# Gathering tokens for expert groups: two groups at a time, one-pass products, high and low parts

### What does this kernel compute?

```python
def _grouped_moe(h, router_w, router_b, w_gate_up, w_down):
    t = h.reshape(bsz * seq, d)
    scores = jax.nn.sigmoid((t @ router_w).astype(jnp.float32))
    biased = scores + router_b.astype(jnp.float32)
    grp_top = lax.top_k(biased.reshape(-1, N_GROUPS, EXPERTS_PER_GROUP), TOP_K)[0]
    grp_sel = jnp.argmax(jnp.sum(grp_top, axis=-1), axis=-1)
    in_grp = (jnp.arange(N_EXPERTS) // EXPERTS_PER_GROUP)[None, :] == grp_sel[:, None]
    _, top_idx = lax.top_k(jnp.where(in_grp, biased, -jnp.inf), TOP_K)
    sel = jnp.take_along_axis(scores, top_idx, axis=-1)
    w = sel / jnp.sum(sel, axis=-1, keepdims=True)
    gates = jnp.sum(jax.nn.one_hot(top_idx, N_EXPERTS, dtype=jnp.float32) * w[..., None], axis=1).astype(t.dtype)
    for e in range(N_EXPERTS):
        gu = t @ w_gate_up[e]
        hid = jax.nn.silu(gu[:, :D_EXPERT]) * gu[:, D_EXPERT:]
        y = y + gates[:, e:e + 1] * (hid @ w_down[e])

# in each layer
h = _rmsnorm(x, norm_g[i, 1]) * (1 + sc2) + sh2
x = x + g2 * _grouped_moe(h, router_w, router_b, moe_w_gate_up[i], moe_w_down[i])
```

### Which lines change?

The normalised tokens are stored a second and third time as fp32r: `xn_high`, copied by ScalarE, and `xn_low`, the difference, taken by VectorE; both lie in `area`, where the retention and gated-MLP buffers are dead. `sel` becomes fp32r and holds two groups, so one product has 256 columns, and each block of `gathered` takes four products (high and low, two token tiles) instead of two. Groups 0 and 1 are gathered at the head of the stage, into four banks instead of two. Groups 2 and 3 are gathered inside group 1, in two halves after granules 16 and 18, with a wait for the first half's modulation ahead of the second. Modulation works on 256 columns and is divided between ScalarE and VectorE in another way; each group still takes its own high and low split. The two inner groups are written out instead of looped on TensorE, ScalarE and VectorE. `h_moe` takes the router's tokens in place of `h_all`. The path for groups with over 128 tokens is fitted to the new layout. The diff, cut:

```diff
@@ -140,8 +140,10 @@
         const = sb("const", [P, 3 * P + 2 * SEQ])
         scratch = sb("scratch", [P, 2, 512])
         mixture = sb("mixture", [P, 2, 512])
-        sel = sb("sel", [P, TT, P])
+        sel = sb("sel", [P, TT, 2, P], F32R)
         sel_t = sb("sel_t", [P, SEQ], F32R)
+        with nc.sbuf_tensor("xn_high", [P, TT, D], F32R) as xn_high, nc.sbuf_tensor("xn_low", [P, TT, D], F32R) as xn_low:
+            pass
         area = sb("area", [P, 8192])
         ones = sb("ones", [P, P])
         mod = sb("mod", [P, 2, 4, KC])
...
@@ -206,7 +208,8 @@
         u_t = xn[:, :, :].rearrange("p t n -> p (t n)").rearrange("p (k n) -> p k n", k=KC)
-        gathered = area[:, 2048:3072].rearrange("p (k n) -> p k n", k=KC)
+        h_moe = area[:, 4096:6144].rearrange("p (k n) -> p k n", k=KC)
+        gathered = area[:, 6144:8192].rearrange("p (k n) -> p k n", k=KC)
         y_high, y_low = h_high[:, :, P:SEQ], h_low[:, :, P:SEQ]
         hid = area[:, 4096:5120].rearrange("p (b n) -> p b n", b=2)
         more_terms = area[:, 5120:6144].rearrange("p (b n) -> p b n", b=2)
...
@@ -521,24 +525,22 @@
             sum_mod(7, 6)
-            def gather_products(bank, done):
-
-                for k in range(KC):
-                    for t in range(TT):
-                        last = pe.matmul(ps[:, bank if k // 4 else 0, (k % 4) * P:(k % 4 + 1) * P], xn[:, t, k * P:(k + 1) * P], sel[:, t, :],
-                                         start=(t == 0), stop=(t == 1))
-                    if k % 4 == 3:
+            def gather_products(ks, bank, n, done):
+
+                for i, k in enumerate(ks):
+                    to = ps[:, bank + i // 2, (i % 2) * SEQ:(i % 2) * SEQ + n * P]
+                    for part in (xn_high, xn_low):
+                        for t in range(TT):
+                            last = pe.matmul(to, part[:, t, k * P:(k + 1) * P], sel[:, t, 0:n, :].rearrange("p n s -> p (n s)"),
+                                             start=(part is xn_high and t == 0), stop=(part is xn_low and t == 1))
+                    if i % 2:
                         last.then_inc(done, 1)
-            def gather(layer, g, bank):
-
-                pe.wait_ge(sel_ready, g + (GROUPS * layer + 1))
-                gather_products(bank, gather_done)
-
-            def gather_gates(done):
+            def gather_gates(half, done):
                 for t in range(TT):
-                    last = pe.matmul(ps[:, 7, SEQ:SEQ + PER_GROUP], sel[:, t, :], own_gates[:, t, :], start=(t == 0), stop=(t == 1))
+                    last = pe.matmul(ps[:, 7, SEQ:SEQ + PER_GROUP], sel[:, t, half, :].bitcast(F32), own_gates[:, t, :],
+                                     start=(t == 0), stop=(t == 1))
                 last.then_inc(done, 1)
             def experts(layer):
...
@@ -566,12 +568,14 @@
                 pe.matmul(ps[:, 5, GROUPS:2 * GROUPS], ones[:, :], members[:, 0:GROUPS], start=False, stop=True)\
                     .then_inc(place_done, 1)
                 keep_going(7, 2)
-                gather(layer, 0, 3)
+                pe.wait_ge(xn_low_s, TT * (layer + 1))
+                pe.wait_ge(sel_ready, 2 * layer + 1)
+                gather_products(range(KC), 0, 2, gather_done)
                 def gates_and_count():
                     pe.wait_ge(route_ready, layer + 1)
-                    gather_gates(gates_done)
+                    gather_gates(0, gates_done)
                     for t in range(TT):
                         last = pe.matmul(ps[:, 6, 0:GROUPS], ones[:, :], rt[:, 1, t * GROUPS:(t + 1) * GROUPS],
                                          start=(t == 0), stop=(t == 1))
...
@@ -595,7 +599,7 @@
                             k = 2 * j + kc
                             for i, (a, w) in enumerate(((h_high, w_high), (h_high, w_low), (h_low, w_high))):
                                 for h in range(2):
-                                    last = pe.matmul(ps[:, 2 * (e % 2) + h, :], a[:, k, 0:P],
+                                    last = pe.matmul(ps[:, 2 * (e % 2) + h, :], a[:, k, (g % 2) * P:(g % 2 + 1) * P],
                                                      w[:, m % SPLIT, kc, h * 512:(h + 1) * 512],
                                                      start=(k == 0 and i == 0), stop=(k == KC - 1 and i == 2))
                         last.then_inc(w_used, 1)
...
@@ -624,10 +628,8 @@
                     for s, (e, kind, j) in enumerate(MOE_ORDER):
                         if kind == "up":
-                            if s == 0:
-                                pe.wait_ge(hg_low, g * 2 + (2 * GROUPS * layer + 1))
-                            if s == 2:
-                                pe.wait_ge(hg_low, g * 2 + (2 * GROUPS * layer + 2))
+                            if s in (0, 2):
+                                pe.wait_ge(hg_low, 2 * (GROUPS * layer + g) + 1 + s // 2)
                             if s == 4 and first:
                                 pe.wait_ge(banks_free, 2 * layer + 1)
                             up(e, j, s)
...
@@ -641,16 +643,22 @@
                             turn_hid(0)
                         if s == 4 and last_group:
                             for t in range(TT):
-                                last = pe.transpose(ps[:, 7, t * P:(t + 1) * P], sel[:, t, :], ident)
+                                last = pe.transpose(ps[:, 7, t * P:(t + 1) * P], sel[:, t, 1, :].bitcast(F32), ident)
                             last.then_inc(sel_turned, 1)
                         elif s in (10, 16, 20):
                             turn_hid({10: 1, 16: 2, 20: 3}[s])
-                        if s == 16 and not last_group:
-                            gather(layer, g + 1, 1)
-                            gather_gates(gates_done)
+                        if s == 16 and g == 1:
+                            pe.wait_ge(sel_ready, 2 * layer + 2)
+                            gather_products(range(0, 4), 0, 2, gather_done)
+                        if s == 17 and not last_group:
+                            gather_gates((g + 1) % 2, gates_done)
+                        if s == 18 and g == 1:
+                            pe.wait_ge(gathered_act, 4 * layer + 3)
+                            pe.wait_ge(gathered_dve, 4 * layer + 3)
+                            gather_products(range(4, 8), 0, 2, gather_done)
                 group(0, True)
-                with pe.Fori(1, GROUPS - 1) as g:
+                for g in range(1, GROUPS - 1):
                     group(g, False)
                 group(GROUPS - 1, False, True)
                 keep_going(0, 5)
...
@@ -889,28 +897,29 @@
                 m0 = M_MOE[layer]
                 stage = 2 * layer + 1
                 square_and_root(stage)
-                h_of(stage, h_all, False)
+                for t in range(TT):
+                    act.wait_ge(xn_ready, TT * stage + t + 1)
+                    act.copy(xn_high[:, t, :], xn[:, t, :]).then_inc(xn_high_s, 1)
+                h_of(stage, h_moe, False)
                 act.wait_ge(logits_done, layer + 1)
                 act.activation(scratch[0:N_EXPERTS, 0, 0:SEQ], ps[0:N_EXPERTS, 4, 0:SEQ], ACT.Sigmoid).then_inc(scores_by_expert, 1)
-                def modulate_upper():
-
-                    for k in range(4):
-                        ins = act.activation(gathered[:, k, :], ps[:, 0, k * P:(k + 1) * P], ACT.Identity,
+                def modulate(ks, bank, n=2):
+
+                    for i, k in enumerate(ks):
+                        ins = act.activation(gathered[:, k, 0:n * P], ps[:, bank, i * SEQ:i * SEQ + n * P], ACT.Identity,
                                              scale=mod[:, layer, 3, k:k + 1], bias=mod[:, layer, 2, k:k + 1])
                     return ins
-                def gathered_up(g):
-
-                    act.wait_ge(gather_done, g * 2 + (2 * GROUPS * layer + 1))
-                    modulate_upper().then_inc(gathered_act, 1)
-
                 def gathered_high(g):
-                    act.wait_ge(gathered_act, g + (GROUPS * layer + 1))
-                    act.copy(h_high[:, 0:4, 0:P], gathered[:, 0:4, :]).then_inc(hg_high, 1)
-                    act.wait_ge(gathered_dve, g + (GROUPS * layer + 1))
-                    act.copy(h_high[:, 4:8, 0:P], gathered[:, 4:8, :]).then_inc(hg_high, 1)
+                    two = slice((g % 2) * P, (g % 2 + 1) * P)
+                    for half in range(2):
+                        if g % 2 == 0:
+                            act.wait_ge(gathered_act, 4 * layer + g + half + 1)
+                            act.wait_ge(gathered_dve, 4 * layer + g + half + 1)
+                        ks = slice(4 * half, 4 * half + 4)
+                        act.copy(h_high[:, ks, two], gathered[:, ks, two]).then_inc(hg_high, 1)
                 def take_output(g):
...
@@ -942,15 +951,19 @@
                         if s == 4 and last_group:
                             act.wait_ge(sel_turned, layer + 1)
```

(90 more changed lines are left out.)

### What did one profiled run look like?

The page is one execution under the profiler, slowest core; times in us unless marked ns, Lnnn a source line. Parts: engine busy times, 40 slices in busy tenths (PEclk is TensorE's granted clock), DMA queues, the critical chain, the costliest instruction groups (busy, mean ns, idle before and its releaser), DMA issues.

```text
span 1138.8 us, 14291 instructions
## 1 busy us (share of the span) xinstructions
PE 1075.1 (94%) x5446; PEld 902.3 (79%) x5446; DVE 893.7 (78%) x812; ACT 683.9 (60%) x581; POOL 214.6 (19%) x124
## 2 busy tenths in 40 slices
PE   1799999899999999999989999998999999999997
PEld 1798886687788888888878897988778888888885
DVE  6788675566989989899955687585879898998987
ACT  3643465454767777677746454344557776777774
POOL 0785443320000000001002367541000000000100
PEclk9799999899999999999999998999999999999999
DMA  9947888482789989989944656647449899998992
GB/s 384 376 190 309 304 316 329 178 332 75 294 339 336 390 323 396 355 322 380 417 164 202 276 222 245 248 197 309 148 173 364 308 394 346 346 380 322 377 395 80
DMA packets 48286, 337.07 MB, mean 296 GB/s; under 512 B 5466, under 2 KB 5722, under 8 KB 8544
## 3 DMA queue, kind: packets, MB, share of 16 engines
q1 hardware_dynamic: 46784, 331.48, 75.2%
q0 software_dynamic: 576, 1.60, 0.7%
q10 hardware_dynamic: 864, 3.15, 0.7%
HBM read 332.51 MB, written 4.19 MB: 296 GB/s over the span
## 4 chain that ended last, share of the span: by engine, by line
PE 74%; DVE 11%; ACT 5%; issue 4%; POOL 3%; DMA 2%; SPq 0%; DVEq 0%; ACTq 0%; POOLq 0%
PE ps L598 29%; PE ps L400 17%; PE ps L620 12%; PE ps L422 8%; DVE w_low L287 3%; ACT w_high L281 3%; PE ps L528 2%; DMA ring<-stream_dram 2%; POOL ada_acc L1053 2%; DVE ada_acc L1140 1%; PE ps L495 1%; PE ps L607 1%; PE ps L374 1%; POOL area L1064 1%; DVE area L1140 1%
## 5 line engine op out<-in xcount | busy, mean ns | idle before, releaser
L287 DVE TENSOR_TENSOR w_low<-ring,w_high 128x2048 fp32r<-128x2048 f32 x262 | 612.6, 2348 | 126.3 <-ACT w_high L281 125.0
L281 ACT CAST w_high<-ring 128x2048 fp32r<-128x2048 f32 x262 | 500.1, 1913 | 215.0 <-PE ps L400 62.8
L1053 POOL TENSOR_TENSOR ada_acc<-ada_acc,ring 128x1024 f32<-128x1024 f32 x40 | 113.1, 2828 | 279.9 <-DVE ada_acc L1140 147.1
L598 PE MATMUL ps<-w_high,h_high 128*128 128x512 f32 x512 | 160.6, 395 | 4.0 <-DVE h_low L1468 2.4
L598 PE MATMUL ps<-w_low,h_high 128*128 128x512 f32 x512 | 158.1, 390 | 0.0
L598 PE MATMUL ps<-w_high,h_low 128*128 128x512 f32 x512 | 158.0, 390 | 0.0
L1097 POOL DMA_INDIRECT x<-y_kept_dram,back_i x4 | 10.7, 2684 | 545.2 <-DMA y_kept_dram<-scratch 544.6
L598 PEld LDWEIGHTS ps<-w_high,h_low 128*128 128x128 f32 x512 | 96.2, 188 | 20.3
L598 PEld LDWEIGHTS ps<-w_low,h_high 128*128 128x128 f32 x512 | 96.1, 188 | 20.3
L598 PEld LDWEIGHTS ps<-w_high,h_high 128*128 128x128 f32 x512 | 93.8, 188 | 23.0 <-DVE h_low L1468 2.7
L422 PE MATMUL ps<-h_high,w_high 128*128 128x256 f32 x320 | 91.8, 287 | 3.7 <-ACT area L800 3.7
(11 more groups left out here) (203 smaller groups left out, 1428.3 us busy)
## 6 DMA issues: line engine op xcount, KB each, us to landing
ring<-stream_dram SPq DMA_DIRECT2D x310, 1024.0 KB, 6.9
y_kept_dram<-scratch ACTq DMA_DIRECT2D x6, 512.0 KB, 8.3
rows<-gate_bias_dram SPq DMA_DIRECT2D x4, 512.0 KB, 9.2
x<-x_dram SPq DMA_DIRECT2D x1, 1024.0 KB, 7.2
out_dram<-xn SPq DMA_DIRECT2D x2, 512.0 KB, 3.6
area<-decay_dist_dram SPq DMA_DIRECT2D x1, 512.0 KB, 13.5
rows<-final_g_dram SPq DMA_DIRECT2D x1, 512.0 KB, 4.4
const<-const_dram SPq DMA_DIRECT2D x1, 384.0 KB, 12.7
```

The source lines that it names most:

```text
L281: act.copy(w_high[:, m % SPLIT], ring[:, n % RING]).then_inc(high_ready, 1)
L287: dve.tensor_tensor(w_low[:, m % SPLIT], ring[:, n % RING], w_high[:, m % SPLIT].bitcast(F32), ALU.subtract).then_inc(low_ready, 1)
L598: last = pe.matmul(ps[:, 2 * (e % 2) + h, :], a[:, k, 0:P], w[:, m % SPLIT, kc, h * 512:(h + 1) * 512], start=(k == 0 and i == 0), stop=(k ...
L1053: pool.tensor_tensor(acc, acc, ring[:, ADA_OF[job, kp] % RING, 1, :], ALU.add).then_inc(ada_pool, 1)
```

### What were the times without the change?

| what | value |
|---|---|
| median of three runs | 1139.69 us (1139.66 to 1140.11) |
| the profiled execution's own time | 1140.65 us |
| its span | 1138.8 us |
| TensorE busy | 1075.1 us (94%) |
| VectorE busy | 893.7 us (78%) |
| ScalarE busy | 683.9 us (60%) |
| chain that ended last, by engine | PE 74%, DVE 11%, ACT 5% |
| HBM read | 332.51 MB, 296 GB/s over the span |

### What was predicted before the run?

TensorE was taken to bound the expert stages. Per layer, gathers -7.1 and +0.3 us, modulations -0.8, head +2.1 gave -5.5, -11 in all; 1 us a layer given back left about -9: 1130.5 us, range 1126 to 1137.

### Faster or slower?

The edit saved 0.77% of the run time.

The changed kernel takes 1132.1 us (median of four runs, 1132.05 to 1132.46) where the kernel before, timed beside it, takes 1139.9 us: ratio 0.9923, 95% interval 0.9912 to 0.9935. That is 7.8 us less. The forecast was 1130.5 us with a range of 1126 to 1137.

The account below looks back on a forecast made before the run.

Parts of the forecast that it names:

- TensorE sets the pace in the mixture stages: Expert stages: TensorE busy 71.6 of an inner group's 72 us, so what leaves its queue should leave the time.
- a one-pass product of 256 columns: Gather: 0.12 us each (23.04 / 192), so a pair of groups needs 32 x 0.12 = 3.84 us.
- The longer head: Head of each layer: first expert product 2.9 us later, about 0.8 us back at the third granule, +2.1 us.
- the later first expert product: Head of each mixture stage: first expert product, at 281.76 us before the change, comes 2.9 us later.
- The part on VectorE: Layer head: two subtractions, together 2.28 us, partly hidden by 0.66 us idle, plus two more selections, 0.48 us.
- the step from the gather's start to the first expert product: Layer head: gather's first half no longer comes early, all four banks being read before first weights; no separate size.
- The relief from wider modulations: Near the end of groups 0 and 2: fewer, wider modulations shorten a wait by some 0.4 us, -0.8 us a layer.
- The weight stream: Groups without gather: 68.4 us asks for 376 GB/s, 381 seen at DMA share 0.98; 1 us a layer given back.
- The strongest rival: Weight stream cannot keep up, gathers' time becomes granule waits, longer heads stay: about 1143 us, 0.3% slower; slower given 0.06.

### Why was the prediction right, and which of its steps were off?

The forecast said 9 us less (1130.5 us); the measured time is 7.8 us less (1132.1 against 1139.9 us, ratio 0.9923).

**The main cause of the gain is the TensorE time of the gathers.** Of the 14.1 us that the two layers gain behind their heads, the gathers are 2 x (2 x 3.57 - 0.26) = 13.8 us; the longer heads take 6.0 us back. The forecast was that TensorE sets the pace in the mixture stages, so that whatever leaves its queue leaves the time. Before, each group had a gather of 3.57 us. Now two groups share one of 3.83 us inside group 1. From the place of the old third gather to the same place one group on, the traces show 72.09 us before and 68.51 us after in layer 0, and 72.07 and 68.54 us in layer 1. Over both layers, the stretches from the third granule of weights to the last group's gather place fell by 7.0 + 7.1 = 14.1 us. With the same pairs gathered by fp32 products, without high and low parts, the kernel took 1142.45 us where the kernel before took 1141.67 us (ratio 1.0006, interval 0.9992 to 1.002): a pair then cost 7.2 us, as two gathers did before. So the pairing by itself, with half as many gathers and wider modulations, brings nothing. Writing out the loop over the inner groups in the kernel before brings nothing either (ratio 1.0001, interval 0.9984 to 1.0019).

**The one-pass form needs the pairing.** The forecast took 0.12 us for a one-pass product of 256 columns from other products in this kernel, and that is what the gather's took inside the groups: 16 in 1.92 us. With each gather product of the changed kernel split into two of 128 columns, each of these still took 0.11 us at full clock. So one group gathered by itself in high and low parts would need 32 x 0.11 = 3.5 us, an estimate, as no run gathers that way; that is no less than the 3.57 us in fp32. The second group's 128 columns cost 0.01 us a product. The Trainium skill says in "FP8 and Floating Point Precision" that true FP32 is 4 passes through the array; at 256 columns the traces agree, with 0.45 us for an fp32 product against 0.12 us for the one-pass one. At 128 columns the fp32 product takes 3.57 / 16 = 0.22 us, only twice the one-pass 0.11 us.

**The longer head was foreseen, but sized too small.** The forecast put +2.1 us a layer on it, 2.9 us for the later first expert product less 0.8 us that come back before the third granule. It is +2.7 us in layer 0 and +3.3 us in layer 1. In layer 0 the first expert product came 3.7 us later, and 0.95 us came back. The part on VectorE was right: two subtractions of 1024 columns (2.35 us), partly hidden by 0.66 us of idle time, and two more selections moved the gather's start by 2.0 us, where 2.1 us had been summed. The Trainium skill, "VectorE: DVE Perf Modes", section on the TRN2 errata, gives (N + 151) / 0.96 ns for an fp32 tensor_tensor. By that, as an estimate, one of 1024 columns takes 1.22 us, and the trace agrees: 1220 ns on average, 2.35 us for the overlapping pair. What failed is the step from the gather's start to the first expert product: 0.8 us more had been summed, 1.7 us more were measured. The sum took the gather at 0.12 us a product. But while VectorE did its extra work, TensorE ran out of filler products (products into an unused bank, there to keep it busy) and idled 1.3 us, its granted clock fell to 0.50 (1.2 GHz), and 10 of the 32 products took 0.21 us each. In layer 1 it idled 1.4 us, and 15 products were slow. With five more filler products in the gap the granted clock read 1.00 in both heads, the gather was at full pace, and in layer 0 its start lay 5.75 us ahead of the first expert product instead of 6.69 us, against 5.02 us before the change. That is +0.7 us where +0.8 us had been summed. The kernel as a whole did not get measurably faster by it (ratio 0.9924 against 0.9923): the five products themselves held the gather up by 0.6 us. The Trainium skill, "TensorE: Matmul & The Clock Gate", section on the HAM clock gate, says that the gate goes by how busy TensorE has recently been; the trace of the filled head agrees. The head of the kernel with its gather products split in two does not: there the clock stayed at 0.50 with TensorE busy for 13.89 of 14 us.

**The relief from wider modulations did not come.** The forecast held that fewer and wider modulations would take 0.4 us off a short wait near the end of groups 0 and 2, 0.8 us a layer. Group 0's stretch fell by 0.2 to 0.3 us beyond its gather, group 2's by nothing measurable (3.58 and 3.53 us for a gather of 3.57 us). The wait is still there: TensorE idled 0.40 us in group 2 before the change and 0.36 us after it. In the chain of the changed kernel, group 2 goes through ScalarE's and VectorE's split of a granule before TensorE can go on:

```profile
488.82 1.82 ACT w_high L285
490.67 2.30 DVE w_low L291
493.01 3.02 PE ps L624 x12
```

The kernel before has the same chain there:

```profile
492.90 1.82 ACT w_high L281
494.75 2.30 DVE w_low L287
497.10 3.01 PE ps L620 x12
```

The wait itself, in the kernel before (first line) and in the changed one (second line):

```profile
497.10 0.73 PE L620 MATMUL ps<-w_high,piece_high 128*128 128x512 f32 x2 [0.40 <-DVE w_low L287]
493.01 0.73 PE L624 MATMUL ps<-w_high,piece_high 128*128 128x512 f32 x2 [0.36 <-DVE w_low L291]
```

What holds these splits up lies after granule 20: the high copies and low subtractions of the gathered tokens, and the last expert's turn, all of which the change keeps. The modulations stand four granules ahead of it, where VectorE had time to spare: in the kernel before it idled 1.30 us ahead of the second split after them.

**The weight stream did not take anything back.** The forecast gave 1 us a layer for a stream near its limit. In the stretch that lost its gather, the 68.51 us of layer 0 from group 2 to the last group, the changed kernel read 382 GB/s at a DMA share of 0.98 with TensorE busy for 68.14 us, and it gained the whole 3.6 us. The strongest rival, in which the gathers' time turns into waits for granules and the kernel ends slower at about 1143 us, did not occur. So two misses in one direction (the head by 0.9 us a layer, the groups' stretches by about 0.5 us, as the modulations gave no relief) met one in the other (1 us). That the total came within 1.6 us is in part luck: the path was right, three terms of the sum were not.

**A part of the span's fall is not the change's.** The profiled span fell by 8.5 us, the medians by 7.8 us. Ahead of the gated MLP, 16 transposes took 3.3 us in the kernel before and 2.0 us after. The code there is the same, and TensorE had idled 2.8 and 2.9 us ahead of them. The granted clock differs. In the kernel before (first fence) and in the changed one (second fence) the stretches read:

```profile
577.00:580.00 3.00, 0.69 (x4) 0.26 (x2) 1.83 (x4) 1.23 (x3) 0.00 (x0) 0.96 0.62 214
580.00:584.00 4.00, 3.53 (x18) 3.50 (x19) 0.35 (x1) 1.02 (x2) 0.00 (x0) 0.60 0.93 321
```

```profile
573.00:576.00 3.00, 0.61 (x3) 0.19 (x1) 1.83 (x4) 1.16 (x3) 0.00 (x0) 1.00 0.71 216
576.00:579.00 3.00, 2.49 (x20) 2.41 (x21) 0.62 (x2) 1.04 (x3) 0.00 (x0) 1.00 0.88 324
```

The kernel before with only the loop written out had 2.0 us there, after 3.3 us of idle time, and the other three variants of the changed kernel 3.0 to 3.7 us, with no code changed in that place. The Trainium skill, "TensorE: Matmul & The Clock Gate", says in its part on the HAM clock gate that the gate's observation runs freely, so that the moment of a change varies from run to run. These six traces fit that, two at full clock and four slower, though each is of another kernel; and in 23 executions of the kernel before, the mean granted clock ran from 0.981 to 0.995. How much of the medians' 7.8 us comes from it was not measured.

### What carries over to other kernels?

In a stage whose pace one engine sets, price a change by what it takes out of that engine's queue, and check it by the distance between the same instructions of neighbouring tiles: 72.1 us became 68.5 us for a gather of 3.57 us. When fp32 products are turned into one-pass products with high and low parts, widen them too: at 0.11 us for 128 columns and 0.12 us for 256, the second tile comes almost free, while the narrow form gains nothing. And when work on another engine makes a stage's head longer, look at what TensorE does meanwhile: after a pause of 1.3 us among small products its clock was halved here, and the gather behind it took 0.9 us longer in one layer and 1.4 us in the other (5.01 and 5.53 us, against 4.07 and 4.09 us with the pause filled). Filling the pause with products kept the clock, but did not make this kernel measurably faster.

### What did the runs show of the hardware that was not expected?

- A one-pass product of 128 columns is no cheaper than one of 256: 0.11 and 0.12 us at full clock, 0.217 and 0.213 us at half clock, while one of 512 columns takes 2.72 / 12 = 0.227 us at full clock. The Trainium skill, "TensorE: Matmul & The Clock Gate", section on the back-to-back issue gap, says that in a stream of weight loads and matmuls both set the spacing. A floor by the weight load would fit: in the kernel before, 8 fp32 products of one column, 16 records, took 1.68 us, 0.105 us a record, as the line below shows; and in the half-clock stretch of products of 128 columns the weight loads were busy for 13.73 of 14 us. No run here separates the weight load from a minimum in the matmul itself, so that stays open.

```profile
218.98 1.68 PE ps L374 x16
```

- TensorE's clock fell after idle time of only 1.3 us, with small products of four columns behind the gap and filler products on both sides, and it did not fall after 2.9 us ahead of the gated MLP in the same trace, nor after 3.3 us there in the kernel before with its loop written out. The length of the idle time alone does not decide it in these traces.
- Once at half clock, TensorE stayed there through 64 products of 128 columns, in both layers: 13.9 us, TensorE busy for 13.89 of 14 us, granted clock 0.50. With products of 256 columns the full clock came back after 10 of them in layer 0 and 15 in layer 1.
